# Transposing the attention weights P by a DMA instead of on TensorE

## The edit

A unit's eight transposes on TensorE and ScalarE's copy of them out of PSUM are gone. SyncE issues one transposing DMA per unit, 128 x 1024 in bf16, from `Pn` to `PTs`, as soon as VectorE has normalised the unit; `n` of the next unit and `pv` wait for that DMA's semaphore. The two copies of the caches from DRAM to DRAM stay on SyncE's queue, between the transposes of the ninth and the tenth unit. `Pn` is zeroed once, the identity matrix is no longer loaded, and the layout of `PTs` is that of the DMA.

```diff
                 if g % 2 == 0:
-                    w += [("n", unit(k - 1))] if unit(k - 1) else []
+                    w += [("n", unit(k - 1)), ("pt", unit(k - 1))] if unit(k - 1) else []
                     w += [("s", unit(k))] if unit(k) else []
                     w += [("pv", unit(k - 3))] if unit(k - 3) else []
-                else:
-                    w += [("pt", unit(k - 1))] if unit(k - 1) else []
...
-                elif kind == "pt":
-                    u = it[1]
-                    b = take(BPT, (a_pt, o_))
-                    e.wait_ge(d_id, 48)
-                    e.wait_ge(v_n, 4 * ORD[("n", u)])
-                    for half in range(2):
-                        for blk in range(1 if u[0] == 0 else 0, 2):
-                            for ri in range(2):
-                                c0 = ((half * 2 + blk) * 2 + ri) * 128
-                                ins = e.transpose(bankb(b)[:, c0:c0 + 128], Pn[:, half * 2 + ri, blk * 128:(blk + 1) * 128], identb[:])
-                    ins.then_inc(p_pt, 1)
...
-                    e.wait_ge(a_pt, ORD[("pt", u)])
+                    e.wait_ge(d_pt, 16 * ORD[("pt", u)])
...
-                    e.activation(out=P[:, :, b0:2, :], in_=src[:, :, b0:2, :], func=AF.Copy, bias=0.0, scale=1.0).then_inc(a_pt, 1)
...
                     if o_ > 1:
-                        e.wait_ge(p_pt, o_ - 1)
+                        e.wait_ge(d_pt, 16 * (o_ - 1))
...
-            e.wait_ge(a_pv, 8)
+            def transpose(u):
+                o_ = ORD[("pt", u)]
+                e.wait_ge(v_n, 4 * ORD[("n", u)])
+                if o_ > 2:
+                    e.wait_ge(p_pv, o_ - 2)
+                e.dma_start_transpose(out=PTs[UN[u] % 2], in_=Pn.rearrange("p i s -> p (i s)")).then_inc(d_pt, 16)
+
+            for u in UNITS[:9]:
+                transpose(u)
             e.dma_start(out=ks_d[:, :, :], in_=ck_d[:, DS:WIN, :]).then_inc(d_keep, 16)
             e.dma_start(out=vs_d[:, :, :], in_=cv_d[:, DS:WIN, :]).then_inc(d_keep, 16)
+            for u in UNITS[9:]:
+                transpose(u)
```

More of the change, by code:

```diff
@@ L117, in build_nc @@
     b_d = din("lnb", [128, D])
-    id_d = din("ident", [128, 128])
     dp_d = din("dprompt", [128, 256])
@@ L144, in build_nc @@
         RING = sb("RING", [128, NRING, 2048], BF16)
-        identb = sb("identb", [128, 128], BF16)
         negd = sb("negd", [128, 256], BF16)
@@ L173, in build_nc @@
         Pn = SCR[:, 2080:2592].bitcast(BF16).rearrange("p (i s) -> p i s", i=4)
-        PTs = [SCR[:, 2592 + 512 * i:3104 + 512 * i].bitcast(BF16).rearrange("p (a b s) -> p a b s", a=2, b=2) for i in range(2)]
+        PTs = [SCR[:, 2592 + 512 * i:3104 + 512 * i].bitcast(BF16).rearrange("p (c s) -> p c s", c=8) for i in range(2)]
         ubuf2 = [SCR[:, 3616 + 514 * i:4130 + 514 * i] for i in range(2)]
@@ L225, in slot @@
             return RING[:, i % NRING, :].rearrange("p (k j) -> p k j", k=16)
-        d_qs = sem("d_qs"); d_const = sem("d_const"); d_id = sem("d_id")
+        d_qs = sem("d_qs"); d_const = sem("d_const"); d_tab = sem("d_tab")
         d_xq = [[sem("d_xq%d_%d" % (n, q)) for q in range(4)] for n in range(2)]
@@ L240, in build_nc @@
         p_e = sem("p_e")
-        p_s = sem("p_s"); p_pt = sem("p_pt"); p_pv = sem("p_pv")
+        p_s = sem("p_s"); d_pt = sem("d_pt"); p_pv = sem("p_pv")
         a_k = sem("a_k"); a_v = sem("a_v"); a_q = sem("a_q"); v_q = sem("v_q"); v_ko = sem("v_ko"); v_vo = sem("v_vo")
         v_neg = sem("v_neg"); v_qs = sem("v_qs")
-        v_sk = sem("v_sk"); v_t = sem("v_t"); a_e = sem("a_e"); v_rd = sem("v_rd"); v_n = sem("v_n"); a_pt = sem("a_pt"); a_pv = sem("a_pv")
+        v_sk = sem("v_sk"); v_t = sem("v_t"); a_e = sem("a_e"); v_rd = sem("v_rd"); v_n = sem("v_n"); a_pv = sem("a_pv")
         a_cg = sem("a_cg"); v_cc = sem("v_cc"); v_cu = sem("v_cu"); a_cz = sem("a_cz"); v_t1 = sem("v_t1"); v_s1 = sem("v_s1"); v_s2 = sem("v_s2")
@@ L283, in build_nc @@
                 r_ += 4
-        BS, BPT, BPV = (4, 5), 6, 7
+        BS, BPV = (4, 5), 7
         def unit_lo(u):
@@ L403, in prog_pe @@
                     b = take(BPV, (a_pv, o_))
-                    P = PTs[UN[u] % 2]
-                    e.wait_ge(a_pt, ORD[("pt", u)])
+                    P = PTs[UN[u] % 2].rearrange("p (a r b) s -> p a b r s", a=2, r=2)
+                    e.wait_ge(d_pt, 16 * ORD[("pt", u)])
                     e.wait_ge(a_v, ORD[("v", t)])
@@ L424, in prog_pe @@
                                     c0 = si * 128 + sl * 32
-                                    ins = e.matmul(bank(b)[hs, c0:c0 + 32], lhsT=vc[:, 4 * (2 * h_ + si) + sl, g * 64:(g + 1) * 64], rhs=P[:, half, 0, c0:c0 + 32],
+                                    ins = e.matmul(bank(b)[hs, c0:c0 + 32], lhsT=vc[:, 4 * (2 * h_ + si) + sl, g * 64:(g + 1) * 64], rhs=P[:, half, 0, si, 32 * sl:32 * sl + 32],
                                                    start=False, stop=si == 1 and sl == 3, tile_position=(0, half * 64))
@@ L623, in prog_dve @@
                         e.tensor_scalar(out=nsnks[:], in0=nsnks[:], scalar1=-1.0, scalar2=None, op0=ALU.mult).then_inc(v_neg, 1)
-                        e.wait_ge(v_neg, 2)
-                        e.wait_ge(d_id, 48)
+                        e.memset(Pn, 0.0).then_inc(v_neg, 1)
+                        e.wait_ge(v_neg, 3)
+                        e.wait_ge(d_tab, 32)
                     if o_ > 2:
@@ L799, in prog_pool @@
                 e.dma_start(out=XT[:, 16 * o:16 * (o + w)], in_=xt_d[:, 16 * o:16 * (o + w)]).then_inc(d_x[n], 16)
-            e.dma_start(out=identb[:], in_=id_d[:, :]).then_inc(d_id, 16)
-            e.dma_start(out=negd[:], in_=dp_d[:, :]).then_inc(d_id, 16)
-            e.dma_start(out=tabs, in_=ds_d.rearrange("p (a s) -> p a s", a=4)).then_inc(d_id, 16)
+            e.dma_start(out=negd[:], in_=dp_d[:, :]).then_inc(d_tab, 16)
+            e.dma_start(out=tabs, in_=ds_d.rearrange("p (a s) -> p a s", a=4)).then_inc(d_tab, 16)
             for i in range(4, 8):
@@ L952 @@
     shared = {"w": np.stack(ws), "wo": np.ascontiguousarray(wos), "cw": cw, "snk": snk, "snks": np.ascontiguousarray(snks),
-              "lng": lng, "lnb": lnb, "ident": np.eye(128, dtype=f32), **_host_tables()}
+              "lng": lng, "lnb": lnb, **_host_tables()}
     xp = np.asarray(x_prompt, f32)
```

## The program it belongs to

```python
s = einsum('...qkgd,...skd->...kgqs', q, k) * HEAD_DIM ** -0.5 - slopes * delta   # masked
p = exp(s - m);  denom = sum(p) + exp(sink - m)
o = einsum('...kgqs,...skd->...qkgd', p / denom, v)
```

## The kernel as it stood

| | before |
|---|---|
| time, median of 3 | 1842.96 us (1841.98 to 1842.97) |
| profiled execution, its own time | 1842.67 us |
| its span, slowest core | 1841.1 us |
| TensorE busy | 1798.6 us, 98% |
| VectorE busy | 716.6 us, 39% |
| ScalarE busy | 449.2 us, 24% |
| chain that ended last | PE 88%, DMA 3%, DVE 3%, issue 3%, ACT 2% |

### Its profile

One profiled execution on the slowest core, in us unless ns is written; L12 is line 12 of the kernel. 1 busy time (PEld: TensorE's weight loads), 2 busy tenths in 40 slices (PEclk: granted clock), 3 DMA queues, 4 the chain that ended last, 5 costly groups with the idle time before them and its releaser, 6 DMA issues.

```text
span 1841.1 us, 29484 instructions; the slowest of 8 cores (1836.3 to 1841.1 us)
## 1 busy us (share of the span) xinstructions
PE 1798.6 (98%) x10384; PEld 944.0 (51%) x10384; DVE 716.6 (39%) x1854; ACT 449.2 (24%) x1124; POOL 164.3 (9%) x191
## 2 busy tenths in 40 slices
PE   6999999999999999999999999999999999999997
PEld 2466654554555545555444444456665555544443
DVE  0000376766666764443212121222222222146666
ACT  0111254555555542111111111111111111003321
POOL 3000000000000000000000000000000000004432
PEclk9999999999999999999999999999999999999999
DMA  9940625302202203322345444536443444576832
GB/s 147 171 71 1 96 41 100 47 11 38 47 1 47 47 1 47 49 35 37 55 77 85 80 69 69 84 65 108 70 67 68 69 70 69 83 192 188 233 129 114
DMA packets 41420, 141.76 MB, mean 77 GB/s; under 512 B 5888, under 2 KB 9472, under 8 KB 38272
## 3 DMA queue, kind: packets, MB, share of 16 engines
q0 software_dynamic: 27440, 97.36, 33.2%
q1 hardware_dynamic: 13840, 42.51, 8.2%
HBM read 218.72 MB, written 22.42 MB: 131 GB/s over the span
## 4 chain that ended last, share of the span: by engine, by line
PE 88%; DMA 3%; DVE 3%; issue 3%; ACT 2%; DVEq 0%; POOL 0%; ACTq 0%; SPq 0%; POOLq 0%
PE ps L449 26%; PE ps L438 20%; PE ps L344 14%; PE ps L457 13%; PE ps L477 11%; DMA QA<-x 2%; PE ps L354 2%; ACT SCR L508 2%; DMA RING<-w 1%; DVE SCR L651 1%; PE ps L398 1%; PE ps L411 1%; PE ps L316 1%; PE ps L371 1%; DVE SCR L696 0%
## 5 line engine op out<-in xcount | busy, mean ns | idle before, releaser
L438 PE MATMUL ps<-XT,RING 128*128 128x512 bf16 (+2 forms) x2560 | 494.2, 347 | 0.0
L449 PE MATMUL ps<-XT,RING 128*128 128x512 bf16 (+2 forms) x2560 | 483.7, 347 | 0.0
L449 PEld LDWEIGHTS ps<-XT,RING 128*128 128x128 bf16 x2560 | 250.5, 98 | 220.1
L438 PEld LDWEIGHTS ps<-XT,RING 128*128 128x128 bf16 x2560 | 241.8, 98 | 208.9 <-issue 11.9
L716 DVE SCALAR_TENSOR_TENSOR SCR<-SCR,ps 128x512 f32<-128x512 f32 (+2 forms) x80 | 48.6, 607 | 481.5 <-PE ps L457 481.5
L775 POOL DMA_DIRECT2D RING<-w x140 | 74.5, 539 | 1267.4 <-PE ps L438 544.4
L508 ACT ACTIVATE SCR<-SCR,nm 128x257 f32<-128x257 f32 (+1 forms) x272 | 133.5, 493 | 169.2 <-DVE nm L636 158.6
L344 PE MATMUL ps<-XT,RING 128*128 128x512 bf16 (+2 forms) x768 | 147.3, 354 | 19.6 <-DMA RING<-w 13.9
L566 ACT ACTIVATE SCR<-ps 128x512 f32<-128x512 f32 (+2 forms) x80 | 42.6, 533 | 426.2 <-PE ps L449 426.2
L457 PE MATMUL ps<-QA,RING 128*128 128x512 bf16 (+2 forms) x640 | 130.7, 347 | 0.0
L457 PE MATMUL ps<-YC,RING 128*128 128x512 bf16 (+2 forms) x640 | 130.7, 347 | 0.0
(11 more groups left out here) (123 smaller groups left out, 1372.0 us busy)
## 6 DMA issues: line engine op xcount, KB each, us to landing
RING<-w POOLq DMA_DIRECT2D x140, 512.0 KB, 6.8
y<-RING SPq DMA_DIRECT2D x16, 1024.0 KB, 5.1
XT<-x SPq DMA_DIRECT2D x17, 512.0 KB, 5.4
YC<-x SPq DMA_DIRECT2D x17, 256.0 KB, 9.6
QA<-x SPq DMA_DIRECT2D x17, 256.0 KB, 9.3
XT<-xt POOLq DMA_DIRECT2D x8, 512.0 KB, 23.5
YC<-w POOLq DMA_DIRECT2D x8, 512.0 KB, 43.0
XT<-wo POOLq DMA_DIRECT2D x2, 2048.0 KB, 28.5
```

What stands on the lines that cost most here:

```text
L438: ins = e.matmul(bank(b)[:, 0:w], lhsT=slot(i)[:, kc, :], rhs=xcut(n)[:, kc, :], start=kc == 0, stop=kc == 15)
L449: ins = e.matmul(bank(b)[:, 0:w], lhsT=slot(i)[:, kc, :], rhs=xcut(n)[:, kc, :], start=kc == 0, stop=kc == 15)
```

## On the chip

The edit cost 4.4% of the run time.

The kernel became slower: 1925.0 us (1917.5 to 1929.6, 4 runs) against 1842.96 us, ratio 1.0443, 95% interval 1.0401 to 1.0485. The profiled execution took 1924.84 us; its slowest core spans 1923.3 us. The other cores span 1894 to 1916 us, 56 to 80 us more than the same cores before; the slowest, core 2, spans 84.7 us more.

A forecast was written before the change was run, and what follows sets the result against it. The prediction took TensorE, busy for 98% of the span, to bound the kernel. From 1843 us it took 30 for transposes, added 4 for stalls and 8 for the tenth unit: 1825 us, range 1806 to 1880.

The forecast's parts named there:

- TensorE bounds the kernel, and 0.45 us per unit, 30 us in all, leave its list: TensorE's list: eight transposes per unit hold it 0.45 us; 66 full sets go, taking 30 us off the time.
- A transposing DMA takes 3 to 5 us and mostly hides: DMA loop between units: landing estimated at 3 to 5 us; about 6 us fits on average, 3.3 us in a tight place.
- More where it meets a weight load; I allow 4 us of stalls: Transposing DMA meeting a 512 KB weight load of 6.8 us: lands later than 3 to 5 us; 4 us allowed for stalls.
- A late DMA delays the score evictions and then TensorE: VectorE works in order, so a normalisation waiting for a late DMA holds up score evictions, then TensorE; no separate size.
- The tenth unit waits behind the cache copies, about 8 us once: SyncE's queue: if order is kept, the tenth transpose lands some 18 us after issue; about 8 us lost once.
- The other side: Loop through the DMA: about 8 us each landing adds 2.3 us for each of 67 steps, about 1980 us; slower overall: 0.32.

## Looking back

### Why the prediction was wrong

The forecast was 1825 us, a gain of 18; the kernel took 1925.0, a loss of 82.

**The main cause** is that the transposing DMA shares the DMA engines with the weight loads. The attention runs in 68 units, with one transposing DMA each. At the end of each convolution channel, once in ten units, four weight loads start within 10 us; a transposing DMA issued among them lands after up to 18.7 us instead of 3.0 (11 to 18 us on the slowest core). The first unit's DMA meets four more loads, and a cache load, and lands after 25.3 us there. VectorE waits for it in order, the scores are evicted late, and TensorE, which bounds the kernel, stands still (7.9 us at one channel end, 73.4 us in all on the slowest core) and then runs at half its clock for some us. With the weight loads cut to 64 of 2048 columns and nothing else changed, the kernel took 1845.06 us, so 80 of the 82 us hang on the loads.

The Trainium skill, "DMA: Bandwidth & Descriptors", section "Issuing engines are not separate DMA queues", says that DMAs run on the same 16 engines and interleave whichever engine issued them; the trace agrees: 3.0 us for SyncE's DMA alone, 13.4 us amid GpSimd's loads.

Point by point:

- *TensorE bounds the kernel, and 0.45 us per unit, 30 us in all, leave its list.* The size is right, but not all of it is gained. With the loads cut and the two cache copies moved behind the last transposing DMA the kernel took 1831.57 us, ratio 0.9931, about 18 us short of the full 30. In that run, on the slowest core, the scores of successive units come 7.68 us apart instead of 8.12 away from the channel ends, as forecast. At one channel end three steps took 20.6 us instead of 18.3. TensorE waits up to 2.1 us there for VectorE to evict scores, and then has a granted clock of 0.50 for 3.4 us. Over the stage in which attention and convolution are threaded together TensorE was without work for 559.6 - 537.2 = 22 us against 13 before, and its busy time fell by 554.6 - 537.2 = 17 us instead of 30. So about 9 us went to waiting and, as an estimate, 13 us to the clock. A second buffer for the normalised weights, `Pn`, on top left the time at 1832.75 us, so the DMA's ordinary landing isn't what holds TensorE.
- *A transposing DMA takes 3 to 5 us and mostly hides.* Right for the ordinary unit: the median was 3.1 us and 59 of 68 on the slowest core made no stall worth naming.
- *More where it meets a weight load; I allow 4 us of stalls.* **This is the step that failed.** The mechanism was named, its size was not worked out: the term was 4 us and measured 80. The prediction took a load of 6.8 us as a single thing to meet, now and then, and though it saw a place with only 3.3 us free, it set the landing against a mean step of 7.3 us. In fact the loads come four at a time, at the channel ends, so the meeting is certain, once in ten units, and the 1056 packets of the DMA are spread over much of the burst (8.3 us at one channel end, 1.4 us when quiet). And VectorE's normalisations do not come evenly: before the change they were 4.5 us and 7.3 to 11.8 us apart by turns, and the unit that meets the burst stands before a step of 4.5 us, with some 3.4 us free. The trace before the change could have told; its load issues stand in fours (start, length, engine, line, idle time before and what ended it):

```profile
627.25 0.53 POOL L775 DMA_DIRECT2D RING<-w  x1 [63.19 <-PE ps L438]
629.77 0.53 POOL L775 DMA_DIRECT2D RING<-w  x1 [1.99 <-PE ps L438]
632.82 0.53 POOL L775 DMA_DIRECT2D RING<-w  x1 [2.52 <-PE ps L438]
636.18 0.53 POOL L775 DMA_DIRECT2D RING<-w  x1 [2.83 <-PE ps L438]
```

- *A late DMA delays the score evictions and then TensorE.* Right, but the cost of the clock was left out: when TensorE had stood still for some us, its granted clock fell to the 1.2 GHz level. At one channel end it was 0.50 over the 8 us in which work resumed. Over the whole stage the busy time fell by only 4.5 us though 30 us of work had left, so by this estimate about 25 us of the loss are clock, not waiting.
- *The tenth unit waits behind the cache copies, about 8 us once.* Right: its DMA landed after 16.7 us (forecast: 18), and TensorE stood still for 6.35 us. With the loads cut the same DMA landed after 22.6 us and the stall was 12.8 us; putting the copies last there brought 1845.06 down to 1831.57, 13.5 us.
- *The other side: a DMA of 8 us every time, by small pieces or by sharing with the loads, 1980 us.* Sharing and small pieces do act, but not every time: ordinary units kept their pace, and nine units in 68 did it. Its sum has a slip as well: it takes 6.8 us, the landing of a load, as the pace in place of the 7.3 us worked out before; with 7.3 us it would be 1.8 us for each of 67 steps, 1946 us.

A second buffer for `Pn` alone didn't cure it: 1901.9 us, ratio 1.0298. The lateness, up to 24 us, then reached TensorE through the product with V, 52 us of waits on one core. What makes the DMA late was split by plain copies of the same 256 KB in its place: 1868.28 us in rows of 2 KB, 1889.95 us in pieces of 256 bytes, 1925.0 us transposing. So part is the shared engines, part the small pieces, part the transposing; with one run for each copy the parts are sizes only. At one channel end the first packet moved about 4 us after the issue in all three, and the packets were then spread over 1.5, 5.2 and 8.3 us. How the engines choose between the queues isn't shown.

### What to carry to other kernels

Moving work from the bounding engine to a DMA puts a landing time into a loop of waits, and the median of that landing isn't what to compare with the slack: take the worst one, at the place where other transfers come in a burst, against the shortest step there. Here the stalls of the bounding engine also cost clock behind them: 87 us more without work, and by estimate about 25 us more for the matmuls after. And once the bounding engine sheds work, look which engine ends last at the tightest steps; here the waits for VectorE and the clock behind them kept about 18 of the 30 us.

### What was not expected of the hardware

- A transposing DMA of 128 x 1024 in bf16 from SBUF to SBUF took 3.0 us undisturbed; a plain copy of the same bytes took 2.3 us in rows of 2 KB and 2.9 us in pieces of 256 bytes. The first packet moved 1.1 to 1.3 us after the start of the issue in all three, so the difference lies in the packets. The Trainium skill, "Advanced Engine Details and Errata", section "X-Bar Transpose (TRN2)", says that such DMAs are as fast as regular ones. That holds here against pieces of the same size (3.0 and 2.9 us), not against long rows, and amid the weight loads not at all: at the channel ends 12.9 us on average and at most 18.7, against 7.5 and at most 10.5 us in rows.
- The issue itself can take long: the tenth transposing DMA, behind two cache copies of 1920 KB, held SyncE for 8.9 us in its issue alone (usual: 1.23 us) and landed after 16.7 us. What the issue waits for isn't shown.
